# Order of squares, transposes and projection products in one attention and convolution layer on 8 cores

## What was changed

Six things are changed. (1) The squares of tiles 2 to 5 stand directly ahead of the first block of their tile, at steps 2, 6, 10 and 14, instead of behind blocks 1, 4, 8 and 12; their sums and roots move with them. (2) The squares of the context stand behind three of the four bias products, and VectorE's scaling of the context behind the bias copies. (3) The transposes of key tile 5 move from step 17 to 19, among the gate products, and those of query tiles 5 and 6 one step or more ahead. (4) The last convolution group makes its SiLU part ahead of its last part, ScalarE runs one small Exp ahead of the attention, and the first scores and exponentials wait for less. (5) The two products with a zero matrix that cleared the accumulators of each head are gone; the first product of each bank has the start flag instead. (6) The first half of the attention takes one projection product in each step from step 2 on, instead of two in every second step from step 9 on; the multiplications of the output weights by the gate (`fold`) are spread, two of them into the last convolution group.

```diff
         ones_f = fixed("ones_f", [128, 128])
-        zeros_bf = fixed("zeros_bf", [128, 128], BF16)
         sh_bf = fixed("sh_bf", [128, 16, 2], BF16)
...
         ROT_AT = {2: 0, 4: 1, 6: 2, 8: "c", 10: 3, 12: 4, 15: 5, 18: 6, 21: 7}
-        PUT_AT = {5: 0, 7: 1, 9: 2, 11: "c", 13: 3, 15: 4, 17: 5, 22: 6, 26: 7}
+        PUT_AT = {5: 0, 7: 1, 9: 2, 11: "c", 13: 3, 15: 4, 19: 5, 22: 6, 26: 7}
         Q_ROT_AT = {19: 0, 20: 1, 22: 2, 24: 3, 25: 4, 27: 5, 28: 6, 30: 7}
-        Q_PUT_AT = {27: 0, 28: 1, 29: 2, 30: 3, 31: 4, 33: 5}
+        Q_PUT_AT = {27: 0, 28: 1, 29: 2, 30: 3, 31: 4, 32: 5, 33: 6}
...
+        def groups(i):
...
+            return (1, 2, 0, 3) if i < 7 else (1, 2, 3, 0)
...
                 return vec_cv("uh", i)
-            g, tt = (1, 2, 0, 3)[(k - 1) // 2], (k - 1) % 2
+            g, tt = groups(i)[(k - 1) // 2], (k - 1) % 2
             if g == 1:
...
         xbuf = (0, 1, 0, 1, 2, 3, 0, 4)
-        FIRST = 9
-        fold_at = {}
-        for c, i0 in enumerate((4, 8, 22, 39)):
-            for k in range(4):
-                fold_at[i0 + k] = (c, 4 * k)
+        FIRST = 2
...
+        fold_at = {3: (1, 8), 8: (1, 12), 30: (2, 8), 36: (2, 12), 42: (3, 8), 48: (3, 12)}
+        for k in range(8):
+            fold_at[57 + 6 * k] = (k // 2, k % 2 * 4)
         early_at, y_at = {}, {}
-        fill = [(n, j) for n in range(16) for j in range(4)]
+        fill = [(n, j) for n in range(16) for j in range(8)]
         n = 0
         for i in range(8 * NP):
-            while n < len(fill) and n < (i - FIRST) * 64 // (132 - FIRST):
+            while n < len(fill) and n < (i - FIRST) * 128 // (132 - FIRST):
                 early_at.setdefault(i, []).append(fill[n])
...
                     e.wait_ge(*vec_bias("c"))
-                elif o == 6:
+                elif o == 5:
                     e.wait_ge(*vec_sum("diag", "x", 5))
...
-            e.wait_ge(*d_ctx())
-            e.wait_ge(*vec_sum("diag", "x", 1))
-            gram(xctx, range(2), 7, "c")
             e.wait_ge(*vec_bias("shift"))
...
             bias(6, 0, wq[1], "q", 1)
+            e.wait_ge(*d_ctx())
+            e.wait_ge(*vec_sum("diag", "x", 1))
+            gram(xctx, range(2), 7, "c")
             e.wait_ge(*vec_bias("v"))
...
                     k_put(PUT_AT[s], 0)
-                kv(n)
-                if s in (1, 4, 8, 12):
+                if s in (2, 6, 10, 14):
                     t = 2 + s // 4
...
                     gram(xa[(t + 1) % 2], range(4), gram_bank(t), "x", t)
+                kv(n)
...
                 if i == 0:
-                    e.wait_ge(*act_kt(5))
+                    e.wait_ge(*act_kt(4))
                 elif i == 1:
...
                 e.wait_ge(*d_wcv[i % 3](i))
-                if i == 0:
-                    q_put(6)
                 bh = bank(use % 7)
...
                 use += 1
-                for g in (1, 2, 0, 3):
+                for g in groups(i):
                     for tt in range(2):
...
                         e.wait_ge(*vec_on("on", it - 1))
-                    for j in range(2):
-                        e.matmul(bank(4 + j, 260), zeros_bf[:], KT[:, 0, 0:260], start=True, stop=False)
                 e.wait_ge(*act_exp(i))
...
                         r = e.matmul(o_bank(q // 2)[:, q % 2, :], PT[i % 4][:, c * 512 + q * 128:c * 512 + q * 128 + 128],
-                                     V[:, ch, g, :], start=False, stop=ch == NCHUNK - 1 and q % 2 == 1)
+                                     V[:, ch, g, :], start=ch == 0 and q % 2 == 0, stop=ch == NCHUNK - 1 and q % 2 == 1)
                 r.then_inc(pe_pv.up(i))
...
             e.wait_ge(*act_gc("silu", 7, 1))
+            scores(0)
             e.wait_ge(*vec_cv("b", 7, 1))
-            scores(0)
             for i in range(len(steps)):
...
                     c, blk = n // 4, 4 + n % 4
-                    e.wait_ge(*vec_fold(c, 8 + j // 2 * 4))
-                    if n == 0 and j == 0:
-                        e.wait_ge(*vec_gate(7))
-                        e.wait_ge(*pool_mix(7))
-                    if j == 0 and n > 0:
-                        e.wait_ge(*vec_early(n - 1))
-                    for kc in (8 + 2 * j, 9 + 2 * j):
-                        r = y(blk, c, kc, 7, kc == 8, kc == 15)
-                    if j == 3:
+                    if n % 4 == 0 and j % 4 == 0:
+                        e.wait_ge(*vec_fold(c, 8 + j))
+                    if n == 0:
+                        e.wait_ge(*pool_mix(j))
+                    if j == 0:
+                        e.wait_ge(*(vec_early(n - 1) if n else vec_gate(7)))
+                    r = y(blk, c, 8 + j, 7, j == 0, j == 7)
+                    if j == 7:
                         r.then_inc(pe_early.up(n))
...
                 n = 16 + s
-                if n == 18:
-                    x_root(2)
+                if s in (2, 6, 10, 14):
+                    x_root(2 + s // 4)
                 if n > 17:
...
                     k_norm(NORM_AT[s])
-                if s in (5, 9, 13):
-                    x_root(2 + s // 4)
                 if s == 17:
...
                 if i == 0:
-                    q_put(6)
                     e.wait_ge(*vec_q("rot", 7))
...
                     e.wait_ge(*pe_cv(i, 3, tt))
-                    e.activation(out=sgc[:, tt * 512:tt * 512 + 512], in_=bank((use + 7 + tt) % 7),
+                    e.activation(out=sgc[:, tt * 512:tt * 512 + 512], in_=bank((use + 1 + 2 * groups(i).index(3) + tt) % 7),
                                  func=AF.Silu).then_inc(act_gc.up("silu", i, tt))
...
+            e.activation(out=smx[:, 3:4], in_=eps_sb[:], func=AF.Exp)
...
-            e.wait_ge(*vec_cv("b", 7, 1))
+            e.wait_ge(*vec_cv("a2", 7))
             for i in range(len(steps)):
...
             e.memset(ones_f[:], 1.0)
-            e.memset(zeros_bf[:], 0.0)
             e.memset(eps_sb[:], EPS).then_inc(vec_const.up("eps"))
...
             e.tensor_copy(out=sh_bf[:], in_=m_sb[:, 0:16, :]).then_inc(vec_bias.up("shift"))
-            token_sums(7, 0, 2, rs_c[:], ("c",), vec_sum("x", 1))
-            for kc in range(16):
-                ts(xctx[:, kc, :], xctx[:, kc, :], gm[:, kc, 1:2], ALU.mult).then_inc(vec_cx.up(kc))
             e.wait_ge(*act_root("halo"))
...
             k_add(0)
+            token_sums(7, 0, 2, rs_c[:], ("c",), vec_sum("x", 1))
+            for kc in range(16):
+                ts(xctx[:, kc, :], xctx[:, kc, :], gm[:, kc, 1:2], ALU.mult).then_inc(vec_cx.up(kc))
             e.wait_ge(*pe_bias("c"))
...
             for s in range(34):
-                if s in (5, 9, 13):
+                if s in (6, 10, 14):
                     t = 2 + s // 4
...
+            def fold(c, k0):
+                e.wait_ge(*d_wo[c]("w"))
+                e.wait_ge(*vec_gate(2 * c + 1))
+                w = wo[c][:, k0:k0 + 4, :]
+                tt(w, w, gate_bc[:, c * 512:c * 512 + 512].unsqueeze(1).broadcast_to([128, 4, 512]),
+                   ALU.mult).then_inc(vec_fold.up(c, k0))
...
                     gate(i - 1)
+                if i == 7:
+                    fold(0, 8)
+                    fold(0, 12)
                 bh = bank(use % 7)
...
                     e.wait_ge(*pe_cv(i, 0, t))
-                    tt(acc2[:, s0], bank((use + 5 + t) % 7), acc_c[:, s0], ALU.mult).then_inc(vec_cv.up("b", i, t))
+                    tt(acc2[:, s0], bank((use + 1 + 2 * groups(i).index(0) + t) % 7), acc_c[:, s0], ALU.mult).then_inc(vec_cv.up("b", i, t))
                 use += 9
...
-            def fold(c, k0):
-                e.wait_ge(*d_wo[c]("w"))
-                w = wo[c][:, k0:k0 + 4, :]
-                tt(w, w, gate_bc[:, c * 512:c * 512 + 512].unsqueeze(1).broadcast_to([128, 4, 512]),
-                   ALU.mult).then_inc(vec_fold.up(c, k0))
...
                 for n, j in early_at.get(i, ()):
-                    if j == 3:
+                    if j == 7:
                         e.wait_ge(*pe_early(n))
...
                 for n, j in early_at.get(i, ()):
-                    if j == 3:
+                    if j == 7:
                         c, blk = n // 4, 4 + n % 4
```

More of the change, by code:

```diff
@@ L1309, in conv_rows @@
                 return w_conv[i].rearrange("p (k g n) -> p k g n", g=4, n=128)
-            e.wait_ge(*d_cst())
             def own_load(q):
```

## The program it belongs to

```python
h = rms_norm(x, norm_g) * (1.0 + scale[:, None, :]) + shift[:, None, :]     # h_ctx likewise, from ctx
q, k, v, ga, b, cg, hh, gc = split_proj(h @ w_in)
q, k, v = qk_heads(q, k, v, q_norm_g, k_norm_g)      # RMS norm per head
q, k = axial_rope(q, row, col), axial_rope(k, row, col)
attn = silu(ga) * latent_attention(q, k, v, kc, vc)  # one softmax over 256 context and 4096 latent keys
conv = silu(gc) * (b * short_conv(cg * hh, conv_w))
y = jnp.concatenate([attn, conv], axis=-1) @ w_out
out = rms_norm(x + gate[:, None, :] * y, final_norm_g)
```

## Baseline

| | |
|---|---|
| time, median of 3 runs | 1039.96 us (1039.33 to 1040.67) |
| the profiled execution's own time | 1040.81 us |
| its span, slowest core (all cores) | 1039.2 us (1026.5 to 1039.2) |
| TensorE matmuls busy | 933.2 us (90%) |
| VectorE, ScalarE busy | 368.4 us, 471.4 us |
| TensorE's wait for the context load | 5.5 us |
| TensorE's waits for VectorE ahead of projection products in bank 7 (xc) | 3.9 us, 2 times |
| granted TensorE clock, 260 to 312 us and 312 to 364 us | 0.91, 0.93 |
| granted TensorE clock, 728 to 936 us | 1.00 |

### One profiled run, no edit

How to read it: one execution, slowest core, us unless ns; L and a number is a source line. 1 busy time by engine, 2 the same in 40 slices (tenths; PEclk the granted TensorE clock), 3 DMA queues, 4 the chain that set the end, 5 groups by cost and what they waited for, 6 DMA issues and landing times.

```text
span 1039.2 us, 18121 instructions; the slowest of 8 cores (1026.5 to 1039.2 us)
## 1 busy us (share of the span) xinstructions
PE 933.2 (90%) x7064; PEld 525.6 (51%) x7064; DVE 368.4 (35%) x620; ACT 471.4 (45%) x646; POOL 50.6 (5%) x65
## 2 busy tenths in 40 slices
PE   0368999879678999999999999989999999999996
PEld 0234455445345444444444444656666666666652
DVE  0013024355778694222221223754111022232236
ACT  1002213534655453000000001878998888877753
POOL 2020000100000000110111111000000000000000
PEclk9658999989988999999999999899999999999998
DMA  8999995895655545956775554931110412020224
GB/s 116 162 169 163 172 167 105 144 167 127 121 102 123 122 81 110 168 98 112 122 119 89 106 93 81 171 94 52 62 59 35 158 67 82 1 82 1 83 82 162
DMA packets 25586, 112.58 MB, mean 108 GB/s; under 512 B 1952, under 2 KB 10144, under 8 KB 17952
## 3 DMA queue, kind: packets, MB, share of 16 engines
q0 software_dynamic: 15312, 78.65, 46.0%
q1 hardware_dynamic: 10192, 32.78, 9.2%
HBM read 177.48 MB, written 12.58 MB: 183 GB/s over the span
## 4 chain that ended last, share of the span: by engine, by line
PE 75%; DMA 14%; DVE 4%; ACT 4%; issue 3%; POOL 0%; DVEq 0%; ACTq 0%; another core or an unknown queue 0%; POOLq 0%
PE PS L570 22%; PE PS L349 12%; PE PS L606 10%; PE PS L621 10%; PE PS L590 10%; DMA wm<-w_mod 6%; PE PS L377 4%; PE PS L401 4%; DMA xa<-xT 3%; DMA own<-xq 3%; ACT PT L894 2%; PE PS L369 2%; DMA xctx<-ctxT 2%; DVE wo L927 1%; DVE on L930 1%
## 5 line engine op out<-in xcount | busy, mean ns | idle before, releaser
L894 ACT ACTIVATE PT<-PS,smx 128x1024 bf16<-128x1024 f32 x272 | 294.4, 1112 | 56.8 <-PE PS L590 54.1
L570 PE MATMUL PS<-own,wcv 128*128 128x512 bf16 x1024 | 228.9, 378 | 0.0
L606 PEld LDWEIGHTS PS<-V,PT 128*128 128x128 bf16 x2176 | 146.0, 98 | 58.2 <-issue 3.5
L606 PE MATMUL PS<-V,PT 128*128 128x130 bf16 x2176 | 167.0, 221 | 0.5 <-ACT PT L894 0.4
L590 PE MATMUL PS<-qT,KT 128*128 128x512 bf16 x544 | 162.8, 382 | 3.9 <-ACT PT L894 3.5
L570 PEld LDWEIGHTS PS<-own,wcv 128*128 128x128 bf16 x1024 | 98.5, 97 | 117.5
L401 PE MATMUL PS<-wkv,xa 128*128 128x512 bf16 x384 | 87.7, 387 | 0.0
L621 PE MATMUL PS<-wo,mixC 128*128 128x512 bf16 x256 | 76.6, 381 | 6.4 <-DVE xc L927 3.9
L590 PEld LDWEIGHTS PS<-qT,KT 128*128 128x128 bf16 x544 | 49.4, 98 | 54.9 <-issue 10.7
L621 PE MATMUL PS<-wo,mixA 128*128 128x512 bf16 x256 | 66.0, 379 | 0.7 <-DVE mixA L927 0.7
L401 PEld LDWEIGHTS PS<-wkv,xa 128*128 128x128 bf16 x384 | 37.6, 100 | 44.3 <-issue 3.6
(11 more groups left out here) (158 smaller groups left out, 887.2 us busy)
## 6 DMA issues: line engine op xcount, KB each, us to landing
wm<-w_mod POOLq DMA_DIRECT2D x16, 1024.0 KB, 21.0
wcv<-w_conv POOLq DMA_DIRECT2D x8, 2048.0 KB, 17.0
xa<-xT POOLq DMA_DIRECT2D x6, 2048.0 KB, 31.0
wgt<-w_gate POOLq DMA_DIRECT2D x8, 1024.0 KB, 19.4
wo<-w_out POOLq DMA_DIRECT2D x4, 2048.0 KB, 18.6
out<-xo SPq DMA_DIRECT2D x16, 512.0 KB, 3.5
own<-xq POOLq DMA_DIRECT2D x4, 1024.0 KB, 23.0
tabk<-tab SPq DMA_DIRECT2D x8, 512.0 KB, 7.3
```

The source lines that it names most:

```text
L570: r = e.matmul(b, w[:, kc, g, :], hT[tt][:, kc, :], start=kc == 0, stop=kc == KC - 1)
L606: r = e.matmul(o_bank(q // 2)[:, q % 2, :], PT[i % 4][:, c * 512 + q * 128:c * 512 + q * 128 + 128], V[:, ch, g, :], start=False, stop=ch ...
L894: e.activation(out=PT[i % 4][:], in_=bank2(i % 2 * 2), func=AF.Exp, scale=SM_SCALE, bias=smx[:, 2:3]).then_inc(act_exp.up(i))
```

## Measured

Faster: a run takes 1.3% less time than it did.

The changed kernel takes 1026.78 us (median of 4 runs, 1025.4 to 1027.69), the kernel before 1040.05 us in the same comparison: 13.3 us less, ratio 0.9872 (95% interval 0.9854 to 0.9889). The profiled execution took 1027.69 us, its span is 1026.1 us on core 5; the cores lie between 1019.1 and 1026.1 us, where they lay between 1026.5 and 1039.2 us. Some executions fall into a second, slower state, in which the cores of one die show a lower granted clock; all times and medians here leave these out.

What follows compares the result with a forecast made beforehand. The prediction took TensorE to bound the kernel nearly everywhere, with VectorE then pacing the key/value stage. Its terms, 12 + 1 + 3.5 + 1.3 + 1 + 1, made about 20 us, less some unseen waits: 1021 us, range 1011 to 1030.

Steps and rivals of the forecast that it cites:

- Step 1: Key/value stage: TensorE's waits, 14.0 us for tiles of other tokens and 4.6 us for a rotated key tile, could nearly all go.
- Step 2: Up to the convolution: VectorE gains about 7 us and sets the pace; with up to 6 us slack, TensorE gains 12.
- Step 3: Context: its 5.5 us wait mostly comes back, as VectorE's scaling has only one product to hide behind; 1 us gained.
- Step 4: Attention: the zeroing products go, 0.22 us in each of 16 heads, giving 3.5 us.
- Step 5: Start of the attention: the table load of 1.28 us leaves, counted as 1.3 us.
- Step 6: Attention, one product each step: earlier filling gives 1 us; about 3 us of new waits cancel most of 3.9 us saved.

Runs made afterwards that it cites:

- the first load: The kernel before, with GpSimd no longer waiting for the constants before issuing its first load: 1038.3 us against 1040.8 us, ratio 0.998.

## Afterwards

### Why the prediction was right or wrong

The direction and the range held: 1021 us was forecast within 1011 to 1030, and 1026.78 us came, 13.3 us less than before where 19 were forecast. The mechanism was right in part. The waits for tiles went and the attention became shorter, but the projection side gave half of what was forecast, because a transfer in VectorE's queue took VectorE's gain away again. That the sum still fell into the range is partly luck: in the attention two errors of opposite sign cancelled.

**The main cause.** Two gains of about equal size make the result. On the projection side TensorE's waits for the tiles of other tokens went, and the slowest core's convolution began at 398.1 instead of 404.8 us; with this side alone the kernel took 1034.8 us, where it took 1040.8 us before. In the attention the time from the first to the last scores went from 352.6 to 345.7 us in the median; with that side alone it took 1032.8 us. What kept the first from being larger is a transfer: the queries' cosine table now runs beside 2 MB of gate weights, lands in 16.8 instead of 6.4 us, and VectorE stands still 15.8 us for it. With the second half of the gate weights held until the tables were in, the kernel took 1016.9 us, 9.9 us less than the changed one.

**Step 1: the waits for other tokens go.** It was said that 14.0 us of waits for tiles and 4.6 us for a late key tile could nearly all go. Right for the tiles: no such wait is left on any core. The 14.0 us were those of the slowest core, the others had waited 7.2 to 12.0 us. The gate products begin 22 us earlier in the median, with the granted clock at 1.00 instead of 0.89 from 260 to 320 us, which was not in the forecast. Rotated keys still make TensorE wait, now 18.5 us on core 0, but for another tile and at another place.

**Step 2: VectorE gains about 7 us and sets the pace, 12 us for the stretch.** This is the term that was mis-sized. That VectorE's queue then sets the start of the convolution was right: TensorE began it 1.8 to 2.2 us behind the rotated query tile it needs, on every core. But VectorE did not get there 7 us earlier. On core 0 it was 13.9 us earlier at the end of key tile 5, and only 3.5 us earlier behind the wait for the cosine table. In the median over the cores the query tile was ready at 392.2 us before and 393.0 us after, so VectorE gained nothing there. The forecast counted the time that VectorE had idled for squares and left out the next wait in its queue, 5.4 us for the table, as if a transfer took the same time wherever it's put. The slack between VectorE and TensorE, taken as up to 6 us, carried the gain: 4.9 us on core 0, where 3.5 + 4.9 is the 8.4 us by which it began its convolution earlier (404.79 to 396.42 us), and about 8 us in the median. Part of this belongs to the first load, which went out 3 us earlier and wasn't in the forecast.

**Step 3: the context gives 1 us.** Not borne out. TensorE no longer waits 5.5 us for the context, but 4.6 us for ScalarE to write the last of the own tokens, ahead of the bias products, and 0.9 us for the scaled context. On core 0 the time from key/value block 14 to the first context block (one started at 206.92, the other at 237.76 us before; 204.68 and 236.19 us after) grew from 30.8 to 31.5 us.

**Step 4: the zero products give 3.5 us.** Too large. Taken out alone they gave 1.4 us. Their 0.22 us in each head was right as work, but half of it stood in a wait that stays. The second half of the attention, eight heads at a granted clock of 1.00, took 185.7 us before, 185.1 us with the zero products alone out and 185.2 us in the changed kernel.

**Step 5: the table load gives 1.3 us.** Right: fetched ahead, together with the turned last convolution group, it gave 1.2 us. The Trainium skill, "ScalarE: Activation LUTs", section "What ACT_TABLE_LOAD costs", has about 1283 ns for such a load; the trace shows 1.28 us.

**Step 6: one product in each step gives 1 us by filling, and costs 3 us of short waits against 3.9 us saved.** That is 1.9 us in all, and the new placing gave more. The attention is 6.9 us shorter, and 1.4 and 1.2 us of it come from the two parts that were run alone, so some 4.3 us are left for the new placing of products and weight multiplications. The larger part of this was missed in the forecast, and it goes with the clock. Before, each of the eight cores had a stretch of lower clock between 640 and 700 us (core 0 had 0.89 and 0.82 of full speed from 650 to 680 us); with the new placing all eight had 1.00 there. Without the new placing, with only the turned convolution group and the early table load, the one core that had 1.00 throughout took 348.7 us, and the median core 351.4 us: 2.7 us. From 348.7 us it is 3.5 us to the 345.2 us of the attention side alone; 1.4 us of them are the zero products, and some 2 us remain for filling and waits, near the 1.9 forecast. This is a sum over several runs, not a run of its own. The waits of VectorE's additions at the shared bank did not vanish: at a clock of 1.00 they were 4.7 us without the new placing and 1.7 us with it, and on core 0 of the changed kernel 2.7 us, where they were 3.9. The short waits weren't measured one by one; at one change of projection, at 652 us, the next product starts 0.29 us later than in an ordinary step, near the 0.2 us forecast.

The errors had both signs. The attention as a whole was forecast at 6.8 us and gave 6.9, which is luck, with zero products too large and the clock left out; the projection side was forecast at 13 and gave 6.7.

**What stays open.** The two sides and the first load, each alone, add to about 17 us by their ratios (6.7, 8.3 and 2.1 us), against 13.3 together; their intervals are wide enough for both, and the first load and the projection side shorten waits for the same transfers. How much the first load gives in the changed kernel wasn't tried. Why the clock falls with two products in every second step and not with one in each was not found either; the weight multiplications were placed anew together with the products, and the two were not tried apart.

### What to carry to other kernels

When a wait for a transfer is taken away, the transfers behind it move too: list what else is issued in the new window, and ask which of them an engine stands still for. A small transfer that starts a long chain (here 512 KB of a table) should go ahead of a large one that isn't needed for another 30 us; one more wait on GpSimd did it and gave 9.9 us, more than either side of the change. An engine's idle times can't be added up as the gain of the stretch: follow its queue to the next wait, and count removed work only where the engine wasn't waiting anyhow. And read the gain over all cores: the slowest core of one execution had the longest waits of all, and showed 3.5 us for a queue that gained nothing in the median.

### What was not expected of the hardware

On core 0 a load of 512 KB took 5.5 to 6.4 us from issue to landing with nothing large beside it and 16.8 us beside a load of 2 MB from another engine's queue.

In the run with only the turned convolution group and the early table load, TensorE's granted clock fell to 0.82 in a stretch where it was 97% busy by the profile (14.55 of 15 us), in its full flow of scores, products with V and pairs of projection products, and in the same run it stayed at 1.00 on another core. With one projection product in each step all 8 cores had 1.00 from 640 to 700 us, in each of the three traces taken (the changed kernel, its attention side alone, and the changed kernel with the tables first).
